# FFN up groups of a hybrid layer on eight cores: two of four channel tiles as whole 128-column blocks with 96 moving columns

### What is the reference?

```python
x = x + jnp.concatenate([o_a, o_b, o_c, o_d], axis=-1) @ w_out
h = rmsnorm(x, norm2_g)                                   # 512 x 1024
gate, val = jnp.split(causal_dwconv(h @ ffn_w_up, ffn_conv_w), 2, axis=-1)   # w_up 1024 x 5632
return x + (jax.nn.silu(gate) * val) @ ffn_w_down         # w_down 2816 x 1024
```

### What was edited?

Channel tiles 2 and 3 of each up group (the two value tiles) are no longer cut into strips. Each of their weight blocks is one matmul with all 128 columns, and its moving operand is 96 columns wide: the 66 of its block and the 30 that follow in `mok`. The extra columns land in PSUM beyond the tile, where tile 3 overwrites those of tile 2, and are not read. Tiles 0 and 1 stay as they were.

```diff
+WIDE = 96
+WHOLE = (2, 3,)
...
-        h2T = mok[:].rearrange("p a t -> p (a t)")[:, 0:KD * WIN].rearrange("p (k t) -> p k t", k=KD)
+        h2_flat = mok[:].rearrange("p a t -> p (a t)")
+        h2T = h2_flat[:, 0:KD * WIN].rearrange("p (k t) -> p k t", k=KD)
...
                     for m in range(4):
                         for k in range(KD):
-                            ins = strips(bank(4 + g % 2, WIN, WIN * m), weights_at(u, L * k + P * m, P), h2T[:, k],
+                            w = weights_at(u, L * k + P * m, P)
+                            if m in WHOLE:
+
+                                ins = mm(bank(4 + g % 2, WIDE, WIN * m), w, h2_flat[:, WIN * k:WIN * k + WIDE],
                                          k == 0, k == KD - 1)
+                            else:
+                                ins = strips(bank(4 + g % 2, WIN, WIN * m), w, h2T[:, k], k == 0, k == KD - 1)
                     ins.then_inc(up_done, 1)
```

### Where does the old version spend its time?

The page is one execution under the profiler, slowest core; times in us unless marked ns, Lnnn a source line. Parts: engine busy times, 40 slices in busy tenths (PEclk is TensorE's granted clock), DMA queues, the critical chain, the costliest instruction groups (busy, mean ns, idle before and its releaser), DMA issues.

```text
span 301.2 us, 8019 instructions; the slowest of 8 cores (295.0 to 301.2 us)
## 1 busy us (share of the span) xinstructions
PE 267.3 (89%) x3496; PEld 190.4 (63%) x3496; DVE 141.9 (47%) x370; ACT 102.5 (34%) x230; POOL 60.7 (20%) x126
## 2 busy tenths in 40 slices
PE   5699899998999999999999997985966959697992
PEld 2244434457778865788987465775963948585850
DVE  1888574986036667424375564302053123424150
ACT  2521458326650000324378834121321111112141
POOL 9420079992130200016531100000000000000000
PEclk9599999999999999999999999996897979888886
DMA  6999607062001013608169996699999999991001
GB/s 167 289 333 339 240 0 277 2 222 65 12 0 11 11 24 81 211 2 264 58 198 318 306 338 241 161 342 295 331 348 336 332 346 335 304 360 55 4 0 35
DMA packets 12210, 57.19 MB, mean 190 GB/s; under 512 B 6544, under 2 KB 6800, under 8 KB 8720
## 3 DMA queue, kind: packets, MB, share of 16 engines
q1 hardware_dynamic: 12176, 56.69, 57.6%
HBM read 56.16 MB, written 0.52 MB: 188 GB/s over the span
## 4 chain that ended last, share of the span: by engine, by line
PE 80%; DVE 6%; issue 6%; ACT 5%; DMA 1%; SPq 0%; DVEq 0%; ACTq 0%
PE ps L641 77%; PE ps L752 2%; DMA hT<-frame 1%; DVE hT L1364 1%; ACT arena L1084 1%; DVE arena L1473 1%; PE ps L715 1%; DVE gq L1326 1%; ACT L1052 0%; ACT L1137 0%; ACT L1087 0%; DVE gkv L1468 0%; DVE arena L1558 0%; DVE s5w L1402 0%; DVE mok L1641 0%
## 5 line engine op out<-in xcount | busy, mean ns | idle before, releaser
L641 PE MATMUL ps<-hT,ring 128*64 128x66 f32 (+2 forms) x432 | 69.9, 339 | 6.4 <-DVE hT L1364 4.3
L641 PEld LDWEIGHTS ps<-hT,ring 128*64 128x64 f32 (+1 forms) x432 | 34.2, 155 | 36.8 <-issue 35.3
L641 PE MATMUL ps<-mok,arena 128*64 128x66 f32 x768 | 27.0, 237 | 7.6 <-issue 7.6
L641 PEld LDWEIGHTS ps<-mok,arena 128*64 128x64 f32 x768 | 26.5, 152 | 9.2 <-issue 9.2
L641 PE MATMUL ps<-ring,hT 128*128 128x256 f32 x128 | 29.3, 382 | 0.3 <-ACT arena L1118 0.3
L1648 DVE TENSOR_TENSOR const<-ps,gate 128x264 f32<-128x264 f32 x11 | 4.8, 433 | 47.5 <-PE ps L641 36.1
L1296 ACT ACTIVATE magz<-const,vec 128x64 f32<-128x64 f32 x44 | 11.7, 337 | 44.8 <-DVE const L1648 44.8
L641 PEld LDWEIGHTS ps<-ring,hT 128*128 128x128 f32 x128 | 23.8, 190 | 4.8 <-issue 1.8
L1654 DVE SCALAR_TENSOR_TENSOR magz<-const,vec,magz 128x64 f32<-128x64 f32 x88 | 18.2, 280 | 13.3 <-ACT magz L1296 13.3
L641 PEld LDWEIGHTS ps<-arena 128*64 128x64 f32 (+1 forms) x444 | 21.0, 146 | 5.4 <-issue 4.2
L641 PE MATMUL ps<-arena 128*64 128x64 f32 (+1 forms) x444 | 23.7, 234 | 0.4 <-ACT arena L1234 0.2
(11 more groups left out here) (302 smaller groups left out, 425.0 us busy)
## 6 DMA issues: line engine op xcount, KB each, us to landing
ring<-weights SPq DMA_DIRECT2D x11, 2048.0 KB, 15.6
arena<-weights SPq DMA_DIRECT2D x8, 2048.0 KB, 18.2
hT<-weights SPq DMA_DIRECT2D x2, 2048.0 KB, 17.7
hT<-frame SPq DMA_DIRECT2D x8, 256.0 KB, 9.2
ring<-weights SPq DMA_DIRECT2D x4, 512.0 KB, 11.3
rot<-weights SPq DMA_DIRECT2D x2, 1024.0 KB, 12.5
s5w<-weights SPq DMA_DIRECT2D x2, 1024.0 KB, 15.9
const<-constants SPq DMA_DIRECT2D x1, 1482.0 KB, 15.9
```

The costliest lines, as they stand in the source:

```text
L641: return pe.matmul(out, lhsT, rhs, start=start, stop=stop)
```

### How fast was the old version?

| what | value |
|---|---|
| time, median of 3 runs | 305.02 us (302.86 to 306.35) |
| time of the profiled execution | 303.1 us |
| its span on the slowest core (core 1) | 301.2 us (cores: 295.0 to 301.2) |
| mean granted TensorE clock, core 1 | 0.934 |
| MATMUL busy | 267.3 us, 89% of the span, 3496 instructions |
| weight loads busy | 190.4 us, 63% |
| VectorE / ScalarE / GpSimd busy | 141.9 / 102.5 / 60.7 us |
| HBM read | 56.16 MB, 188 GB/s over the span |
| chain that ended last | TensorE 80%, VectorE 6%, issue 6%, ScalarE 5% |

### Did it help?

Faster: a run takes 0.61% less time than it did.

The changed kernel takes 301.02 us in the median of 12 runs (299.83 to 302.59), the kernel before 303.07 us in 12 runs beside it. The ratio of times is 0.9939, 95% interval 0.9913 to 0.9965: 0.6% faster. Forecast was 317 us.

What follows compares the result with a forecast made beforehand. The prediction took TensorE to bound the FFN, with weights running ahead. Whole blocks add 23 us, less 6 us of idle and 4 us of clock: net +13 us, so 317 us, range 307 to 328 us.

Steps and rivals of the forecast that it cites:

- The price of the whole blocks: Up groups: two whole tiles in eleven groups, each about 0.95 us more, cost 21 us, or 23 us partly at lower clock.
- The idle that would go: TensorE's idle ended by "issue", mostly in the middle of up groups: about 6 of 14.3 us would go.
- The clock term: After the idle pieces in the FFN: each costs clock afterwards, so fewer of them return perhaps 4 us more.
- TensorE sets the pace; the weights run ahead: FFN, last third: DMA queues near empty from about 271 us, up groups until 289 us, so TensorE's changes land on the end.
- The rival that was named: FFN: all 14.3 us idle vanishes, full clock returns about 7 us, cancelling 21 us, near 304 us; chance of within 1% 0.10.

### Why was the prediction wrong: the idle that pays for the blocks was undersized?

The change makes TensorE work 22 us longer, and the time still falls by 0.6%. The main cause: with strips, TensorE used up its instructions faster than they came while the FFN weights filled the DMA queues. It stopped at fixed places, 128 or 256 matmuls apart, mostly for 1 to 4 us, and ran at 1.2 GHz for a while behind about half of the stops. Each of the 56 stops on the eight cores ended 1.0 to 1.5 us after a packet of instructions had landed. Half of the tiles as whole blocks bring TensorE's pace below that of the supply, so nearly all stops go, and with them the slow stretches. On cores at full clock that gives the 22 us back, all but 0.6 us.

The forecast was +13 us in three terms, 23 - 6 - 4. Point by point:

- **The price of the whole blocks was right, partly by luck.** It was put at 112 to 124 ns per block instruction, however many columns move, and at 21 to 23 us in all. With the FFN's weight traffic cut to about an eighth, where neither version stops, the FFN takes 63.8 us with strips and 85.6 us with two tiles whole: 21.8 us. But the trace shows 112 ns, which makes 22 x (1.79 - 0.94) = 18.7 us. The other 3 us lie where strips and whole blocks follow each other, 0.28 us in each group, which the prediction didn't count.
- **The idle that would go was the step that failed.** The prediction saw the idle (14.3 us, in the middle of groups, about every 256 matmuls) and let 6 us of it go, for the quarter fewer instructions and the longer time of each; no row gave that size. In fact nearly all went: 14.5 us before and 1.0 us after, in the mean of the 8 cores. The idle is the shortfall against a rate. In the strip kernel the ends of four stops lie 14.4, 14.7 and 15.2 us apart on a core at full clock, 256 matmuls each. With strips slowed to 41 ns by more moving columns, and the same number of instructions, they lie 14.7, 14.6 and 15.7 us apart, and the idle falls from 15.1 to 6.3 us (cores at full clock). Two up groups and a down unit of the changed kernel are 208 matmuls in 14.97 us, so 256 take 18.4 us: more than the supply needs, and hardly any idle is left.
- **The clock term was undersized, and partly for the wrong reason.** The prediction let 4 us come back, and thought of the 0.81 of the late groups as something the strips do. That 0.81 sat on four of the eight cores of the profiled run. It also shows with other kernels, whole blocks among them, and on the other four cores the late groups had full clock already. What the change returns is the slow clock behind the stops. On those four cores of before the FFN takes 86.7 us. Less 15.1 us of idle and the 63.8 us that the same instructions need at full clock, 7.8 us are left for it; a mean granted clock of 0.92 there accounts for about 7 us. The changed kernel has 87.3 - 1.0 - 85.6 = 0.7 us of it.
- **"TensorE sets the pace; the weights run ahead" was half right.** TensorE never waits for a weight, but until about 271 us the weight traffic sets how fast its instructions come. With that traffic cut and nothing else changed, the strip kernel falls to 0.9085 of its time (0.9036 to 0.9133), and the changed one only to 0.9828.
- **The rival that was named is nearly what happened**: all idle gone, and enough clock back to cancel the 21 us, near 304 us. It was given far too small a chance. On the four cores at full clock, though, the clock came back from behind the stops and not from a late 0.81.

The sum on cores at full clock: +21.8 us of block time, -14.1 us of idle (15.1 to 1.0), -7.1 us of slow clock, together +0.6 us: 86.7 us before, 87.3 us after. So on such cores the FFN is not shorter. The 0.6% of the whole time lies in the slowest core of each run: in the profiled run of before the four cores at 0.81 took 89.8 us for the FFN. What part of the 0.6% the change brings is not settled here.

Two more runs support the rate. With one tile whole, two up groups and a down unit are 240 matmuls, 13.3 us at full clock behind the last weights and 13.8 to 14.0 us while weights stream, on the fastest core. That is just the pace of the supply, at a little over half the price: an up group takes 4.9 us at full clock, against 3.75 us with strips and 5.74 us with two tiles whole. The kernel took 0.9846 of the time before (0.9803 to 0.9889), less than with none or two tiles whole. With all four tiles whole there was no idle left to save: 1.0522 (1.0467 to 1.0578), an FFN 16 us longer than with two. With 66 instead of 96 moving columns a whole block took the same 112 ns, so the 96 is not what decides.

That instructions come by DMA is seen in the trace: two packets of 16 KB on the instruction queue between two stops that lie 256 matmuls apart. The Trainium skill, "Runtime: NRT & Kernel Launch", section "Instruction fetch mechanics", says that each engine's instruction memory is refilled in blocks of 16 KiB, 256 instructions, over a DMA queue that its sequencer drives, and that the cost of crossing the end of a block is "mostly hidden". The trace agrees on the blocks (128 matmuls and 128 loads are one of them). It does not agree on the cost, here 14.5 us in the FFN, and there the measurement decides. Why the next block starts only some 7 us after the last beside the weight traffic was not tried and stays open.

### What carries over to other kernels?

When an engine with very short instructions idles by "issue" in the middle of its work, count the instructions between the ends of the idle pieces, and the time. If both repeat, and the places are the same on every core, suspect a supply rate, and look whether each stop ends just after a packet on the instruction queue. What matters then is how far the engine's own pace is from that rate: fewer and longer instructions cost little until the engine is slower than the supply. Where the supply is free they cost their full price, as here behind 271 us (two up groups 11.48 us instead of 7.50). Then look for the cheapest form that just meets the rate (one whole tile here, not two), or take traffic off the queues, and size the slow clock behind each stop together with the stop.

### What did the runs show of the hardware?

- While weights streamed at about 340 GB/s, TensorE got 256 matmuls with their 256 weight loads per 14 to 15 us, one pair per 57 ns, at any pace of its own that was faster. At 74 GB/s, 256 strips ran in 7.5 us without a stop.
- The supply came in packets of 16 KB, and TensorE went on 1.0 to 1.5 us after one had landed, at all 56 stops.
- A float32 block of 128 x 128 weights costs 112 ns per instruction with 66, 96 or 128 moving columns. Two strips of 64 columns, which overlap, cost 29 ns per instruction with 66 moving columns and 41 ns with 96. Where the two forms follow each other, an up group takes 0.28 us more.
- In the profiled run of before, the granted clock of 0.81 held cores 0 and 1 of one die and 6 and 7 of the other, and left the other two of each die at full clock. With strips and an eighth of the weight traffic it held cores 2, 3, 6 and 7, and with one tile whole it came and went, on core 4 for 4 to 5 us at a time.
